# Delta rule: subtraction and transpose per direction, and three token turns at an earlier place

## The diff under test

VectorE now does, for each direction in turn, the subtraction, a wait for it, and the transpose; before it did both subtractions and then both transposes. On TensorE turns 3, 4 and 5 stand directly behind the first step's scores, ahead of its first level; before they stood at levels 1 (ahead of `level_pt`), 1 (behind it) and 2 (behind it). ScalarE copies turn 5 ahead of the decays of the next step.

```diff
@@ TensorE, delta @@
                 scores(0, 1)
+                for n in range(TOK_EARLY, TOK_EARLY + 3):
+                    turn_tokens(n)
                 for i in range(STEPS):
...
                     if i == 0:
-                        turn_tokens(3)
                         pe.wait_ge(tok_copied, layer * 2 * TT + TOK_EARLY)
                     if chain:
                         new_values(i - 1, 0, True)
                     level_pt(i, 1)
                     if chain:
                         new_values(i - 1, 0, False)
-                    else:
-                        turn_tokens(4)
...
                     level_pt(i, 2)
                     if chain:
                         updates(i - 1, 0, 1)
-                    else:
-                        turn_tokens(5)
@@ ScalarE, delta @@
                         copy_tokens(3)
                         copy_tokens(4)
+                        copy_tokens(5)
                     if more:
                         decays(i + 1, 0)
-                    if not chain:
-                        copy_tokens(5)
@@ VectorE, delta @@
-                def turn_x(i, lv):
+                def turn_first(i):
                     for d in range(DIRS):
-                        if lv:
-                            ve.wait_ge(xt_done, count_of(layer, i, 2 * UPPER, 2 * (lv - 1) + d))
-                        else:
-                            ve.wait_ge(xt0_ready, count_of(layer, i, 2, d))
+                        ve.wait_ge(xt0_ready, count_of(layer, i, 2, d))
                         V.transpose(Xm[:, d, :], XT[:, x_of(layer, i), d, :]).then_inc(x_turned, 1)
                 def subtract_xt(i, lv):
...
                         V.tensor_tensor(x, x, packed(ps[2 + d][:, 0:HW // 2], lv, DN_HEADS),
                                         ALU.subtract).then_inc(xt_done, 1)
+                        if lv < UPPER:
+                            ve.wait_ge(xt_done, count_of(layer, i, 2 * UPPER, 2 * (lv - 1) + d))
+                            V.transpose(Xm[:, d, :], XT[:, x_of(layer, i), d, :]).then_inc(x_turned, 1)
```

More of the change, by code:

```diff
@@ L2223, in delta @@
                 first_inverse(0)
-                turn_x(0, 0)
+                turn_first(0)
                 for i in range(STEPS):
@@ L2230, in delta @@
                     subtract_xt(i, 1)
-                    turn_x(i, 1)
                     masks(i, 2)
                     subtract_xt(i, 2)
-                    turn_x(i, 2)
                     if chain:
@@ L2243, in delta @@
                     subtract_xt(i, 3)
-                    turn_x(i, 3)
                     masks(i, 4)
@@ L2249, in delta @@
                     subtract_xt(i, 4)
-                    turn_x(i, 4)
                     masks(i, 5)
@@ L2255, in delta @@
                         first_inverse(i + 1)
-                        turn_x(i + 1, 0)
+                        turn_first(i + 1)
                     subtract_xt(i, 5)
```

## The computation

```python
    a_mat = jnp.where(strict, jnp.einsum('bhncd,bhnsd->bhncs', kb, k) * decay, 0.0)
    rhs = jnp.concatenate([v * beta[..., None], kb * jnp.exp(gcum)[..., None]], axis=-1)
    sol = lax.linalg.triangular_solve(a_mat + jnp.eye(DN_CHUNK, dtype=jnp.float32), rhs,
                                      left_side=True, lower=True, unit_diagonal=True)
    u, w = sol[..., :D], sol[..., D:]
...
    def step(s, inp):
        qk_i, qd_i, kd_i, u_i, w_i, gt_i = inp
        v_new = u_i - jnp.einsum('bhck,bhkv->bhcv', w_i, s)
        o_i = jnp.einsum('bhck,bhkv->bhcv', qd_i, s) + jnp.einsum('bhcs,bhsv->bhcv', qk_i, v_new)
        s = s * gt_i[..., None, None] + jnp.einsum('bhck,bhcv->bhkv', kd_i, v_new)
        return s, o_i
```

## The kernel as it stood

| what | value |
|---|---|
| median of 3 runs | 2546.3 us (2545.59 to 2552.79) |
| profiled execution | 2546.18 us, span 2544.3 us |
| granted TensorE clock over the span | 0.955 |
| busy: TensorE, VectorE, ScalarE | 2289.8, 734.0, 299.1 us |
| TensorE matmuls of `level_b` | 1920, busy 78.2 us, mean 242 ns |
| memory traffic in both delta stages | 2 to 5 GB/s |

### Profiler output for the unedited kernel

How to read it: one execution, slowest core, us unless ns; L and a number is a source line. 1 busy time by engine, 2 the same in 40 slices (tenths; PEclk the granted TensorE clock), 3 DMA queues, 4 the chain that set the end, 5 groups by cost and what they waited for, 6 DMA issues and landing times. The chain is left out here.

```text
span 2544.3 us, 35064 instructions
## 1 busy us (share of the span) xinstructions
PE 2289.8 (90%) x14379; PEld 1192.0 (47%) x14380; DVE 734.0 (29%) x1539; ACT 299.1 (12%) x625; POOL 102.0 (4%) x122
## 2 busy tenths in 40 slices
PE   6999888889999999899778789889999788889996
PEld 4443468733444444446468763334443233234433
DVE  2422555413465554443545320110011010110011
ACT  2100331101000000211321110000000000000002
POOL 0000011102000000000021000000000000000000
PEclk9999989899999999999887789999999999999998
DMA  9314500013334343233000069999989999999884
GB/s 344 75 66 164 150 2 4 3 50 119 132 132 154 127 149 109 83 83 100 0 2 3 4 233 411 413 409 412 305 312 410 409 414 411 414 410 410 303 339 189
DMA packets 211856, 525.48 MB, mean 207 GB/s; under 512 B 35681, under 2 KB 89144, under 8 KB 211337
## 3 DMA queue, kind: packets, MB, share of 16 engines
q1 hardware_dynamic: 210841, 521.14, 55.3%
q0 software_dynamic: 880, 2.36, 0.3%
HBM read 522.39 MB, written 1.05 MB: 206 GB/s over the span
## 5 line engine op out<-in xcount | busy, mean ns | idle before, releaser
L1264 PE MATMUL bank<-hT,ring 128*128 128x512 f32 x704 | 306.6, 597 | 3.9 <-ACT hT L1522 3.9
L1407 PE MATMUL bank<-ring,work 128*64 128x512 f32 (+2 forms) x1104 | 258.7, 535 | 23.5 <-DMA ring<-in_moe_w_gate 8.9
L1312 PE MATMUL bank<-hT,ring 128*128 128x512 f32 (+1 forms) x704 | 263.6, 535 | 0.0
L2444 DVE TENSOR_TENSOR work<-work,bank 128x512 f32<-128x512 f32 (+1 forms) x42 | 26.5, 642 | 736.5 <-PE bank L1407 736.5
L1264 PEld LDWEIGHTS bank<-hT,ring 128*128 128x128 f32 x704 | 134.8, 192 | 174.2 <-issue 172.9
L1312 PEld LDWEIGHTS bank<-hT,ring 128*128 128x128 f32 x704 | 133.4, 190 | 127.3 <-issue 122.5
L1407 PEld LDWEIGHTS bank<-ring,work 128*64 128x64 f32 (+1 forms) x1104 | 103.2, 148 | 171.7 <-issue 147.5
L1433 PE MATMUL bank<-ring,work 128*64 128x512 f32 (+1 forms) x576 | 159.5, 597 | 18.7 <-DMA ring<-in_moe_w_down 18.7
L1407 PE MATMUL bank<-work 128*64 128x512 f32 (+1 forms) x576 | 160.5, 598 | 13.2 <-DMA work<-in_moe_w_up 9.3
L1274 PE MATMUL bank<-work,ring 128*128 128x512 f32 x352 | 152.7, 592 | 0.0
L1407 PE MATMUL bank<-qz,work 128*64 128x512 f32 (+2 forms) x560 | 140.4, 554 | 9.9 <-DMA qz<-in_moe_w_gate 7.3
(11 more groups left out here) (297 smaller groups left out, 2176.1 us busy)
## 6 DMA issues: line engine op xcount, KB each, us to landing
ring<-in_moe_w_down SPq DMA_DIRECT2D x144, 512.0 KB, 14.6
ring<-in_moe_w_gate SPq DMA_DIRECT2D x126, 512.0 KB, 14.2
ring<-in_moe_w_up SPq DMA_DIRECT2D x108, 512.0 KB, 14.1
work<-in_moe_w_up SPq DMA_DIRECT2D x108, 512.0 KB, 14.5
ring<-in_w_mod SPq DMA_DIRECT2D x96, 512.0 KB, 4.9
qz<-in_moe_w_gate SPq DMA_DIRECT2D x90, 512.0 KB, 14.2
work<-in_moe_w_down SPq DMA_DIRECT2D x72, 512.0 KB, 13.4
ring<-in_w_in SPq DMA_DIRECT2D x38, 512.0 KB, 5.5
```

What stands on the lines that cost most here:

```text
L1264: last = T.matmul(ps[2 * ft + which][:, lo:N_TOK], wide(sg + which)[:, k, ft * P:(ft + 1) * P], hT[:, k, lo:N_TOK], start=(k == 0), stop=( ...
L1312: last = T.matmul(ps[n % 4][:, t0:N_TOK], wide(s)[:, k, half * P:(half + 1) * P], hT[:, k, t0:N_TOK], start=(k == 0), stop=(k == KT - 1))
L1407: last = T.matmul(ps[bank + (0 if narrow else c)][r_, 0:w], xg[:, kt, r_], tiles[:, k, c * w:(c + 1) * w], start=(kt == 0), stop=(kt == KT ...
L2444: last = V.tensor_tensor(matok[:, c * 512:c * 512 + w], msil[:, c * 512:c * 512 + w], ps[2 + c][:, 0:w], ALU.mult)
```

## On the chip

Faster: a run takes 1.3% less time than it did.

The kernel after takes 2513.2 us (median of 4 runs, 2511.96 to 2514.44) against 2545.95 us before, a ratio of 0.9871 with a 95% interval of 0.9845 to 0.9897.

The account below looks back on a forecast made before the run. The delta stage's serial chain of TensorE and VectorE through the inverse's levels was taken to set the end; 7 to 8 us from levels plus about 5 us from moved turns made about 13 us: 2534 us, range 2525 to 2544.

Parts of the forecast that it names:

- the mechanism on VectorE: Delta stage: first transpose starts 0.45 us after its subtraction, so TensorE starts 0.52 us earlier, within 0.76 us of idle.
- The clock, taken only as a danger: Three more 14.5 us stretches at half clock, about 7 us more TensorE work each: about 2554 us; slower 0.03.
- The gain of a level: Delta stages, steps 1 to 3: about 0.3 us at each of 24 levels over two layers, 7 to 8 us.
- a little more where the clock is half: Levels of steps 1 to 3 at half clock: a gain slightly above about 0.3 us each, no size given.
- not 1.4: Within a level: the second direction's transpose starts at about 1.4 us, having waited for the second subtraction.
- the 0.10 that was read from an update and its follower: VectorE's wait on its own result, between subtraction and transpose, costs 0.10 us beyond the instruction's end.
- The turns in step 0: Three turns moved into the first wait become free: about 0.8 us at each of three places, about 5 us over both layers.

## Afterwards

### Why the prediction was wrong

The direction, the place and the mechanism on VectorE were right: the gain came from the delta stages, where the chain of TensorE and VectorE passes every level on, and it reached the end in full. The size was wrong: 13 us were forecast and 32.7 measured. Two steps failed.

**The clock, taken only as a danger.** The prediction held TensorE's work constant and named the clock solely as the way to a slower end. In the two delta stages TensorE was busy for 14.9 us less with the same matmuls (260.6 to 245.7 us), with 60 us at half clock instead of 110. That is the least that the clock gave, as a block of matmuls in the kernel after can hold a wait that counts as busy. Priced by the time at half clock it is about 18 us, an estimate (50 us less at half clock, TensorE busy for 85% of the stages, and the same 48 records 43% shorter at full clock, 1.59 us for 2.78). This is the largest missing term. With VectorE's order changed alone it was at least 9.0 us, by the same estimate about 11. That the clock can give time back by itself was shown by kernels that shortened no wait of the chain: six small matmuls per level whose results nobody reads, put into TensorE's waits, made the old kernel about 15 us faster (ratio 0.9943, 0.9923 to 0.9963), with 89 us at half clock instead of 110 in the trace. Five such large matmuls in the long wait for the first inverse raised the clock of step 0, the first of a layer's four steps, from 0.50 to 1.00 in the first layer; that kernel was about 7 us faster (0.5 to 14). "TensorE: Matmul & The Clock Gate" in the Trainium skill, section "What's actually happening", says that the default state is throttled and that activity releases the throttle. Both fillings agree with that at the places filled; against it stand 20 us at 0.50 of the clock in the kernel with six added matmuls per level, while TensorE was busy for 19.7 of them.

**The gain of a level, sized too small.** The prediction took 0.3 us for 24 levels of steps 1 to 3, 7 to 8 us, "and a little more where the clock is half". With VectorE's order changed alone TensorE's waits between levels fell from 20.0 to 3.7 us, though part of that came back as waits inside its blocks of matmuls. At full clock a level gained 0.42 us, from 3.23 to 2.81 us between the first subtraction and the second mask; if the 30 level waits of all four steps gain as much, this is 12.6 us, an estimate. The second transpose starts 1.24 us after the first subtraction, not 1.4, chiefly because VectorE's wait for its own result costs 0.04 us beyond the recorded end, not the 0.10 that was read from an update and its follower. "VectorE: DVE Perf Modes" in the Trainium skill, section "The DRAIN you can't avoid", reports that eight copies took the same time with a semaphore after each as with one after the last. Here the measurement differs and decides: the transpose starts 0.39 us after its subtraction where it waits for it, and 0.27 us after an unrelated one (400.81 to 401.08 in the kernel before), so 0.12 us is what the wait costs from start to start. At half clock the first consumer came 1.14 us earlier with the whole change (2.18 to 1.04 us, level 1 of step 0), where the second subtraction's operand comes 1.28 us after the first's; of that the moved turn has a part, since with the order alone the turn still stood there and TensorE got from one product to the next only 0.19 us sooner (3.72 to 3.53 us).

**The turns in step 0, about right.** About 5 us were forecast. Moved alone they gave 6.5 us (1 to 10), and on top of the new order 6.9 us (2520.1 to 2513.2). In the kernel after they did fit into the wait for the first inverse, 0.55 us each at full clock, though the clock still fell to half at the first level of step 0. The interval is too wide to say more than that the size is compatible.

**The main cause of the measured outcome** is VectorE's order, subtraction and transpose per direction: alone it makes the kernel 27.5 us faster (2520.1 us, ratio 0.9899, 0.9878 to 0.9921), where the whole change gave 32.7. Its two delta stages are 25.0 us shorter, 16.0 us in idle and 9.0 us in busy time of TensorE; by the estimates above that is 13 to 14 us of shorter levels and 11 to 12 us of higher clock. The rest is the moved turns.

What stays open is when the clock falls. The runs show that filled or shortened waits were followed by full clock at that place, and that a fall can come later in the same stage all the same. Why the new order keeps the clock up to the end of the first layer's stage, where both fillings lose it, was not isolated. How much of the gain is waits and how much is clock rests on one trace per kernel and on the estimates.

### What to carry to other kernels

Where one engine hands two independent results to the next, finish the first result completely before the second is begun; here the wait on one's own result cost 0.12 us from start to start, and the consumer started 0.58 us earlier. In a stage where TensorE's granted clock is below 1, a shortened wait of TensorE can be worth more than its length, as here, where by estimate 13 to 14 us of shorter levels came with 11 to 12 us from the clock: split the stage's length into idle and busy time, ask of both what the change does to them, and look whether a busy block has come to hold a wait (1.74 us for 1.59 here). And fill the idle time with real work that stands on the chain elsewhere, after looking whether the engine that must drain it is free at that point; the three moved turns were worth about 5 to 7 us.

### What the hardware showed that was not expected

Work that nobody reads made a kernel faster: 384 matmul records of constants in the waits, ratio 0.9943. In its trace the two delta stages ran 89 us at half clock instead of 110, and the shorter stage is the second layer's (147.0 us for 156.1).

The clock stayed at half for 20 us while TensorE was busy for 98% of them (19.70 of 20.00 us), so an engine that is busy in the trace need not be granted the full clock.

Matmuls of 64x64 by 64x32 that alternate between the two halves of the rows ran 0.054 us apart at half clock (48 records in 2.78 us); on one half, and all into the same place of the output, 0.11 us apart (20 in 2.32 us), twice as long. "TensorE: Matmul & The Clock Gate" in the Trainium skill, section "The mechanism", says that a weight load overlaps with running matmuls only where the row groups differ; the two rates agree with it, though no run here parts the half of the rows from the shared place of the output.
